# A hybrid state-space and attention layer on eight cores: input tiles and weight blocks loaded in turn, state inputs in the last input slots, angles on VectorE, output factors on GpSimd

**Trace summary.** The page is one execution under the profiler, slowest core; times in us unless marked ns, Lnnn a source line. Parts: engine busy times, 40 slices in busy tenths (PEclk is TensorE's granted clock), DMA queues, the critical chain, the costliest instruction groups (busy, mean ns, idle before and its releaser), DMA issues.

```text
span 845.7 us, 18747 instructions; the slowest of 8 cores (828.0 to 845.7 us)
## 1 busy us (share of the span) xinstructions
PE 714.6 (84%) x5785; PEld 402.3 (48%) x5785; DVE 498.9 (59%) x1003; ACT 412.0 (49%) x838; POOL 478.9 (57%) x941
## 2 busy tenths in 40 slices
PE   0566789896798799889978987879998998998986
PEld 0534456443455565555544554637443443443432
DVE  1469879893489669967884643472833343342442
ACT  3579664673468657856773444544521121120220
POOL 2699999961999999999999999300000000000000
PEclk9999999998799799989997998999999999999999
DMA  8849654347961327355563292146800601403204
GB/s 190 220 139 165 80 69 113 119 73 95 135 93 15 76 33 107 59 112 81 91 142 124 85 197 93 51 137 190 297 1 0 186 14 50 151 1 98 102 1 149
DMA packets 108665, 87.47 MB, mean 103 GB/s; under 512 B 78336, under 2 KB 93016, under 8 KB 106712
## 3 DMA queue, kind: packets, MB, share of 16 engines
q1 hardware_dynamic: 80088, 65.27, 28.3%
q0 software_dynamic: 25504, 16.52, 15.8%
q10 hardware_dynamic: 2976, 4.49, 1.6%
HBM read 83.66 MB, written 33.54 MB: 139 GB/s over the span
## 4 chain that ended last, share of the span: by engine, by line
PE 63%; DVE 10%; ACT 9%; DMA 8%; issue 7%; SPq 3%; DVEq 0%; ACTq 0%
PE ps L308 63%; DMA szb_d<-szb 3%; SPq L352 2%; ACT PT L1251 2%; DVE xnb L1324 2%; DVE qbf L1318 1%; DMA zal<-za_d 1%; DVE HB L1318 1%; DMA xin<-x 1%; DMA szr<-szb_d 1%; DMA za_d<-zas 1%; ACT rden L1231 1%; ACT rden L1230 1%; DVE ps L1318 1%; DVE nst L1331 1%
## 5 line engine op out<-in xcount | busy, mean ns | idle before, releaser
L308 PE MATMUL ps<-WA,xnT 128*128 128x128 bf16 (+1 forms) x1024 | 162.1, 314 | 22.9 <-DVE qbf L1318 20.1
L308 PEld LDWEIGHTS ps<-WA,xnT 128*128 128x128 bf16 x1024 | 79.6, 102 | 95.5 <-issue 49.8
L308 PE MATMUL ps<-xnT,wg 128*128 128x512 bf16 x512 | 115.7, 379 | 0.1
L1311 ACT ACTIVATE sga<-ps,bias 128x512 f32<-128x512 f32 x32 | 22.0, 688 | 137.3 <-PE ps L308 137.1
L1318 DVE TENSOR_TENSOR PT<-PT,s_band 128x1024 bf16<-128x1024 bf16 (+2 forms) x64 | 56.3, 880 | 45.1 <-ACT PT L1251 44.8
L1251 ACT ACTIVATE PT<-ps 128x1024 bf16<-128x1024 f32 (+2 forms) x64 | 61.4, 959 | 40.6 <-PE ps L308 39.9
L308 PEld LDWEIGHTS ps<-xnT,wg 128*128 128x128 bf16 x512 | 50.0, 98 | 60.7 <-issue 0.5
L308 PE MATMUL ps<-QKT 64*128 64x128 bf16 (+3 forms) x624 | 49.7, 286 | 23.0 <-ACT PT L1251 9.1
L502 POOL TENSOR_TENSOR SX<-SUE,PRE 128x64 bf16<-128x64 f32 x127 | 68.8, 542 | 0.0
L308 PE MATMUL ps<-wo,mixT 128*128 128x512 bf16 x256 | 57.6, 387 | 10.7 <-DVE mixT L1318 10.7
L502 POOL TENSOR_TENSOR PRE<-M,NEWR 128x128 f32<-128x128 f32 x127 | 63.3, 498 | 0.0
(11 more groups left out here) (193 smaller groups left out, 1502.7 us busy)
## 6 DMA issues: line engine op xcount, KB each, us to landing
xin<-x SPq DMA_DIRECT2D x16, 512.0 KB, 8.0
xres<-x SPq DMA_DIRECT2D x16, 512.0 KB, 4.0
out<-xres SPq DMA_DIRECT2D x16, 512.0 KB, 4.8
VA<-vtok SPq DMA_DIRECT2D x64, 64.0 KB, 3.2
wg_d<-w_in POOLq DMA_DIRECT2D x4, 1024.0 KB, 8.6
za_d<-zas ACTq DMA_DIRECT2D x16, 256.0 KB, 2.1
zal<-za_d SPq DMA_DIRECT2D x16, 256.0 KB, 3.3
wg<-wg_d SPq DMA_DIRECT2D x4, 1024.0 KB, 12.6
```

The source lines that it names most:

```text
L308: return T.matmul(out, lhsT, rhs, start=start, stop=stop, skip_group_check=True)
L1311: A.activation(out=M.sga[n % 2][:], in_=pt[:], func=AF.Sigmoid, bias=M.bgate[:, k:k + 1]).then_inc(S(kind), 1)
```

**Old kernel.**

| what | value |
|---|---|
| time, median of 3 runs | 845.38 us (844.28 to 846.43) |
| the profiled execution's own time | 846.82 us |
| its span on the slowest core (core 7) | 845.7 us; the cores have 828.0 to 845.7 us |
| busy: PE, DVE, ACT, POOL | 714.6, 498.9, 412.0, 478.9 us |
| PE busy, by stretch: 40 to 120 us | 54.84 of 80 us |
| PE busy, 200 to 240 us, granted clock | 29.03 of 40 us, 0.78 |
| the 128 matmuls of the state inputs, all between 116.0 and 145.4 us | 29.7 us busy |
| 16 normalisations of an input tile on DVE | 1719 ns each |
| GpSimd's angle operations | 15.22 to 30.89 us |
| last scan operation on GpSimd | ends at 536.60 us |
| first matmul of the second block of state outputs | 564.98 us |

**Task.**

```python
h = rms_norm(x, norm_w)                       # x: (8, 2048, 1024), one batch element a core
u_a, z_a, q, k, v, z_b, g = split(h @ w_in)   # widths 512, 512, 1536, 512, 512, 512, 2048
q = rope_partial(rms_norm(q, q_norm_w), pos)  # 3 patterns x 8 heads x 64, rotation of 16 of the 64
k = rope_partial(rms_norm(k, k_norm_w), pos)
# attention: three dilated bands (128,1) (512,4) (2048,16), merged by softmax of their log-sum-exp
y_b = (attn * silu(z_b)) @ w_proj_attn
# state space, forward and backward, 32 groups of 16 channels, 64 complex states each:
#   ab = exp(lam * dt) (exp, sin, cos of an angle);  bb = (ab - 1) / lam * B
#   x_t = ab * x_(t-1) + bb @ u_t;   y = Re(C x) of both directions + D * u
y_s = gelu(bidir_s5(u_a, ...))
y_a = (glu(y_s @ w_glu + b_glu) * silu(z_a)) @ w_proj_ssm
x = x + (sigmoid(g_a) * y_a + sigmoid(g_b) * y_b) @ w_out
```

**Modification.**

1. The first input tiles and the five weight blocks are ordered in turn, and the distance between a tile's turning and its projection is 7 slots, not 5; the transposes of B and the biases and the casts of weights come two to three slots later.
2. Eight of the sixteen state inputs are made in the input loop's slots 18 to 24, the other eight in the ring.
3. The angles' thirteen operations are VectorE's; the memset of the ones in `VA` comes after the output factors.
4. All sixteen output factors are GpSimd's.
5. Before the first score group ScalarE and VectorE no longer wait for the stores of z_b and of the turned inputs: VectorE waits for them at the fifth group (t = 4).
6. The casts of the later weights (`store_WA`, `w_in_cols`, `rows`) are spread through the scan, and fewer are ordered ahead of it.
7. The rotation has three operations instead of five; the fourth pair of heads copies its numerators out of PSUM as the other three do; ScalarE evacuates queries and keys ahead of the denominators.

```diff
-NCA = 6
+LAG = 7
+NU = 8
...
-        for k in range(4):
-            Y.dma_start(out=M.Br[k // 2][:, k % 2, :],
...
+        load_x(4)
         for blk in range(5):
             load_wa0(Y, blk)
-        for i in range(4, 6):
-            load_x(i)
+            if blk == 0:
+                for k in range(4):
+                    Y.dma_start(out=M.Br[k // 2][:, k % 2, :],
...
+            if blk < 4:
+                load_x(5 + blk)
...
-        for i in range(6, 9):
-            load_x(i)
...
@@ GpSimd
-        step(gt(M.E1[:], M.LRI[:], M.DT[:].unsqueeze(1).broadcast_to([128, 2, 32]), ALU.mult))
...
-        gt(an, an, kf, ALU.add).then_inc(S("pw_e"), 1)
-        G.wait_ge(S("b_tr"), 2)
-        G.memset(M.VA[0][:, :, :, 64:128], 1.0).then_inc(S("va_one"), 1)
...
-        for n in range(16 - NCA):
-            dst, c1, f1, c2, f2 = output_factors((NCA + n) // 2)[n % 2]
+        for n in range(16):
+            dst, c1, f1, c2, f2 = output_factors(n // 2)[n % 2]
...
+        G.wait_ge(S("v_ev"), 4)
+        G.memset(M.VA[0][:, :, :, 64:128].bitcast(F32), ONES).then_inc(S("va_one"), 1)
...
-        for blk in range(5):
+        for blk in range(3):
             store_WA(2, blk)
-        w_in_cols(wza_d, 512, 512, "c_wa3")
-        rows(wglu_d, "w_glu", "c_late")
-        rows(wps_d, "w_proj_ssm", "c_late")
...
         for k in range(128):
-            if k % 8 == 4 and k < 44:
-                store_WA(3, k // 8)
+            if k in (3, 8):
+                store_WA(2, 3 + k // 8)
+            if k == 13:
+                w_in_cols(wza_d, 512, 512, "c_wa3")
+            if k in (19, 24, 29, 34, 39):
+                store_WA(3, (k - 19) // 5)
             if k == 44:
+                rows(wglu_d, "w_glu", "c_late")
+            if k == 50:
+                rows(wps_d, "w_proj_ssm", "c_late")
+            if k == 56:
                 rows(wpa_d, "w_proj_attn", "c_late")
...
@@ TensorE
-        for i in range(1, 23):
+        for i in range(1, LAG + 18):
...
-                T.wait_ge(S("x_evA"), i - 4)
-                proj(0, i - 5)
-                values(0, i - 5)
-            if i >= 7:
-                turn(i - 7)
-            if i >= 21:
-                if i == 21:
-                    T.wait_ge(S("d_wu"), 16)
-                    T.wait_ge(S("ct"), 8)
-                for n in (2 * i - 42, 2 * i - 41):
-                    state_input(ps[n + 4], n)
+                T.wait_ge(S("x_evA"), i - LAG + 1)
+                proj(0, i - LAG)
+                values(0, i - LAG)
+            if i >= LAG + 2:
+                turn(i - LAG - 2)
+            if i >= 18:
+                for n in (i - 18,) if i < 24 else (6, 7):
+                    if n == 0:
+                        T.wait_ge(S("d_wu"), 16)
+                        T.wait_ge(S("ct"), 8)
+                    if n >= 4:
+                        T.wait_ge(S("u"), n - 3)
+                    state_input(ps[4 + n % 4], n)
...
@@ ScalarE
-        for i, n in enumerate((96, 80, 80)):
-            A.wait_ge(S("d_szb%d" % i), n)
-        A.wait_ge(S("d_ut"), 16)
...
+                    elif q == 2:
+                        A.wait_ge(S("d_ut"), 16)
...
@@ VectorE
             for k, (lo, hi) in enumerate(((0, 6), (6, 8))):
-                tt(rp[:, lo:hi, :], q[:, lo:hi, 0:16], M.rope[:, k, i, 1].unsqueeze(1).broadcast_to([128, hi - lo, 16]),
-                   ALU.mult).then_inc(S("rp"), 1)
-            V.wait_ge(S("rp"), 4 * n + 2)
-            for k, (lo, hi) in enumerate(((0, 6), (6, 8))):
-                tt(q[:, lo:hi, 0:16], q[:, lo:hi, 0:16], M.rope[:, k, i, 0].unsqueeze(1).broadcast_to([128, hi - lo, 16]),
-                   ALU.mult).then_inc(S("rp"), 1)
-            V.wait_ge(S("rp"), 4 * n + 4)
+                tt(rp[:, lo:hi], q[:, lo:hi, 0:16].unsqueeze(2).broadcast_to([128, hi - lo, 2, 16]),
+                   M.rope[:, k, i].unsqueeze(1).broadcast_to([128, hi - lo, 2, 16]), ALU.mult).then_inc(S("rp"), 1)
+            V.wait_ge(S("rp"), 2 * n + 2)
...
-        for n in range(NCA):
-            dst, c1, f1, c2, f2 = output_factors(n // 2)[n % 2]
...
-        for i, n in enumerate((96, 80, 80)):
-            V.wait_ge(S("d_szb%d" % i), n)
...
                 if hp == 0 and t == 4:
+                    V.wait_ge(S("va_one"), 1)
+                    V.wait_ge(S("ga"), 16)
+                    V.wait_ge(S("d_ut"), 16)
+                    for i, n in enumerate((96, 80, 80)):
+                        V.wait_ge(S("d_szb%d" % i), n)
```

More of the change, by code:

```diff
@@ L146 @@
 ZAL = [0, 1] * 5 + [2, 3, 4, 5, 6, 7]
-EBANK = {key: (m + 4) % 8 for m, key in enumerate(EARLY)}
+EBANK = {key: 4 + m % 4 if m < NU else (m + 4) % 8 for m, key in enumerate(EARLY)}
 LBANK = {key: m % 8 for m, key in enumerate(LATE)}
@@ L198, in build @@
     M.band = sb("s_band", at + 1024, [128, 1664], BF16)
-    M.rp = [sb("rp%d" % i, at + 4352 + 512 * i, [128, 8, 16], F32) for i in range(2)]
+    M.rp = [sb("rp%d" % i, at + 4352 + 1024 * i, [128, 8, 2, 16], F32) for i in range(2)]
     M.kw = sb("kw", at + 6400, [128, 1], F32)
@@ L223, in build @@
     M.num = sb("num", HB_ + 14336, [128, 512], F32)
+    M.num3 = sb("num3", at + 4352, [128, 512], F32)
     M.SX = sb("SX", SX_, [128, 32, 2, 258], BF16)
@@ L271, in build @@
     M.BBb = sb("BBb", RD_, [128, 2, 32, 16], BF16)
-    M.SC = [sb("SC%d" % i, P2_ + 4096 + 2304 * i, [128, 4, 9, 16], F32) for i in range(2)]
+    M.TB = [sb("TB%d" % i, SCAN + 2304 + 2304 * i, [128, 32, 16], F32) for i in range(2)]
     M.SCG = [sb("SCG%d" % i, SCAN + 2304 * i, [128, 4, 9, 16], F32) for i in range(2)]
@@ L395, in v_orders @@
             va, tok = VN[hp % 2], vtok_d[hp]
+            if hp == 1:
+                Y.wait_ge(S("ga"), 16)
+                for i, n in enumerate((96, 80, 80)):
+                    Y.wait_ge(S("d_szb%d" % i), n)
             for q in range(4):
@@ L519, in gpsimd_program @@
         G.memset(M.zst[:], 0.0).then_inc(S("zst"), 1)
-        G.wait_ge(S("d_tau"), 16)
-        G.wait_ge(S("lri"), 2)
-        G.wait_ge(S("dt"), 1)
-        step(gt(M.E1[:], M.LRI[:], M.DT[:].unsqueeze(1).broadcast_to([128, 2, 32]), ALU.mult))
[L525 to L545, removed]
-        gt(an, an, kf, ALU.add).then_inc(S("pw_e"), 1)
-        G.wait_ge(S("b_tr"), 2)
-        G.memset(M.VA[0][:, :, :, 64:128], 1.0).then_inc(S("va_one"), 1)
+        ex, an = M.pex[:], M.pan[:]
         G.wait_ge(S("pw_exp"), 1)
@@ L597, in gpsimd_program @@
         after()
-        G.wait_ge(S("ll_tr"), 1)
+        G.wait_ge(S("wa_cast"), 5)
+        G.wait_ge(S("bb"), 2)
         for q in range(8):
@@ L608, in gpsimd_program @@
                 k = 2 * q + ri
-                if k == 0:
+                if k == 1:
                     w_in_cols(M.wU[:], 0, 512, "d_wu")
-                elif k in (2, 4, 6, 8, 10):
-                    store_WA(1, k // 2 - 1)
-                elif k == 12:
+                elif k in (4, 6, 8, 10, 12):
+                    store_WA(1, k // 2 - 2)
+                elif k == 14:
                     w_in_cols(M.wzb[:], 3584, 512, "d_wzb")
@@ L769, in tensor_program @@
         ins.then_inc(S("ll_tr"), 1)
-        T.wait_ge(S("d_bias"), 48)
-        T.transpose(ps[1][:, 0:24], M.brow[:], identf[0:24, 0:24])
-        T.transpose(ps[1][0:16, 32:64], M.drow[:], identf[0:32, 0:32]).then_inc(S("bias_tr"), 1)
         T.wait_ge(S("d_id"), 16)
         x_tile(0)
-        T.wait_ge(S("lri"), 1)
-        T.wait_ge(S("dt"), 1)
-        T.wait_ge(S("bias"), 1)
-        for i in range(1, 23):
+        for i in range(1, LAG + 18):
             if i < 16:
                 x_tile(i)
-            if i in (2, 3):
+            if i == 3:
+                T.wait_ge(S("d_bias"), 48)
+                T.transpose(ps[1][:, 0:24], M.brow[:], identf[0:24, 0:24])
+                T.transpose(ps[1][0:16, 32:64], M.drow[:], identf[0:32, 0:32]).then_inc(S("bias_tr"), 1)
+            if i in (4, 5):
                 T.wait_ge(S("d_brow"), 64)
-                for k in (2 * i - 4, 2 * i - 3):
+                for k in (2 * i - 8, 2 * i - 7):
                     for h in range(16):
@@ L787, in tensor_program @@
                 ins.then_inc(S("b_tr"), 1)
-            if 5 <= i < 21:
-                if i == 5:
+            if LAG <= i < LAG + 16:
+                if i == LAG:
+                    T.wait_ge(S("lri"), 1)
+                    T.wait_ge(S("dt"), 1)
+                    T.wait_ge(S("bias"), 1)
                     T.wait_ge(S("braw"), 2)
@@ L814, in tensor_program @@
             pt = ps[(m + 4) % 8]
-            if m < 4:
+            if m < NU:
                 continue
-            if m >= 8:
+            if m < NU + 4:
+                T.wait_ge(*freed(EARLY, m - 4))
+            elif m >= NU + 8:
                 T.wait_ge(*freed(EARLY, m - 8))
-            elif m == 4:
+            elif m == NU + 4:
                 T.wait_ge(S("qn"), 16)
-            elif m == 6:
+            elif m == NU + 6:
                 T.wait_ge(S("v_ev"), 4)
-            elif m == 7:
```

(140 more changed lines are left out.)

47 lines of the change are left out of this document (13 added, 34 removed).

**Outcome.** New time over old: 0.9859, so faster.

The changed kernel takes 834.21 us (median; 832.23 to 847.79), beside 844.88 us for the kernel before (844.28 to 846.43) on the same chip. The ratio is 0.9859, with a 95% interval of 0.9833 to 0.9885, so it is faster by 1.4%, about 11 to 12 us. The forecast was 820 us.

A forecast was written before the change was run, and what follows sets the result against it. Up to attention's start one chain on TensorE and its partners was taken to bound the kernel, GpSimd running beside it with some slack. Gains of 5 + 7 + 6.6 + 3 + 1.4 + 2 = 25 us gave 820 us, range 808 to 835.

The forecast's parts named there:

- the second block of state outputs, now at 565, moves to about 540, so it holds: Last ring: with the scan ending around 535 us, the second block, starting near 540 us, was expected to hold.
- The forecast's slow side: GpSimd starts no earlier, factors gate the fifth score group, scan ends near 571 us: about 852 us; chance of slower 0.06.
- Attention's start: First score groups: z_b's stores no longer waited for, 6.6 us; some 3 us of clock; 1 or 2 us from casts.
- The contention that was put at 1 or 2 us: At attention's start: casts no longer contending with the stores of z_b, 1 or 2 us gained.
- The factors' move: Six more output factors on GpSimd, 26.6 us of added work, set against the angles and the gap before the scan.
- The input loop and the state inputs: Ahead of attention: loop ends 3 to 8 us earlier (5 in the sum); moving eight state inputs gains 7 us.
- the half of the moved work: Eight state inputs, about 15 us, leave the chain; perhaps half disappears in the input loop's waits, so 7 us gained.
- GpSimd: start: Scan on GpSimd starts near 205 us instead of 212.72 and ends around 535 us.
- the sum: All gains over the whole kernel: 5 + 7 + 6.6 + 3 + 1.4 + 2 = 25 us, so 820 us.

**Why the prediction was right in its direction and wrong in its size.**

The forecast was 25 us, to 820 us, with a range of 808 to 835 us. Measured were 834.21 us beside 844.88, ratio 0.9859 (0.9833 to 0.9885), so 11 to 12 us: less than half of it.

**The main cause of the measured outcome.** The work up to attention ends some 20 us earlier (first exp at 192.5 us instead of 212, median of the cores), and about half of it is lost again, most of that because GpSimd's scan is not earlier: its last step is at 534 us, 6 us later than before, where the last ring needs it 16 us sooner. With the last half of the scan's even states left out (the short scan), so that it ended at 492 us, the changed kernel took 820.05 us, ratio 0.9666 (0.9593 to 0.9739). The same cut in the kernel before gave 0.9942 (0.9898 to 0.9987) only. And with six output factors put back on VectorE in the changed kernel the first exp came 10.5 us later than without, at 203 us, and the kernel took 835.12 us, ratio 0.9853: being late at the front cost next to nothing.

**The step that failed: "the second block of state outputs, now at 565, moves to about 540, so it holds".** The scan was forecast to end around 535 us and the second block to start at about 540; measured were 534 and 542.5. Those times were near, though they were read from the slowest core: on the median core the block had started at 557 us, not 565, so it moved by 14.5 us and not 25. What was mis-sized is the cost of so small a margin, put at 0. With the short scan in both kernels the changed one is 21 us ahead at the first GELU matmul and 24 at the end (median core); with the whole scan 16 and 10. So the scan's late end costs some 9 us behind that point, and up to 5 more are lost before it, in attention, for a reason that is open. By the runs' times the change brought 23 us with the short scan in both (842.99 and 820.05 us) and 11 to 12 as it is.

Of those 9 us a part can be read. The second block runs at half clock on cores 0, 1 and 5 of the changed kernel and takes them 52 us from its start to the mixing, where the other five take 41 us: 11 us, on cores that were the furthest ahead. The wait for the scan itself is small (1.9 us, on core 5 alone). With all factors moved to GpSimd in the kernel before, six cores waited for the scan (2.7 to 15.8 us), all six ran 27 to 44 us at half clock, and the two that didn't wait had no such stretch. But the link isn't strict: cores 0 and 1 of the changed kernel have the stretch after a wait of 1.6 us for VectorE, one core that had waited 1.0 us for the scan has none, and with the scan shortened in the kernel before one core has 27.3 us of it with no wait for the scan at all. What starts it is open. Nor does it alone set the time: the slowest core of the profiled execution, core 2 (834.5 us), has no such stretch and was late for another reason, told below; cores 1 and 0 with it ended at 831.4 and 829.8 us. The forecast's slow side had the scan end near 571 us; it needed no such delay, an unchanged end was enough.

**Attention's start: the size was right, the reason was wrong.** The forecast gave 6.6 us of TensorE's idle time, 3 us of clock and 1.4 us of less contention, 11 us together, to the waits for z_b's stores taken out ahead of the first score group. Between the last z_b matmul and the first exp there were 15 us before and 3.5 now, so 11.5 us were gained. But with exactly those waits put back the first exp came at 191 us, no later. The store was slow (14.7 us) because GpSimd's cast orders fell among the stores, three from 181.55 us and four more from 196.59 us; with all factors on GpSimd and nothing else changed, the first orders came at 200.24 us, behind the stores, the longest store took 4.0 us, and the first exp came 14 us earlier. The contention that was put at 1 or 2 us was the whole term. The factors' move was priced only as a load on GpSimd, 26.6 us for six; ten had taken 44.4 us and sixteen took 66.1, so six more cost 21.7, but the move brought this gain with it.

**The input loop and the state inputs: 12 us forecast, 8 measured.** The last state input and the last z_b matmul are 7 and 8 us earlier. The tiles did come before their weights, but the projections start 2 us later (49.5 us for 47.5): ahead of them TensorE now waits 4.8 us for the last weight cast (2.8 before) and 14.7 us for normalised tiles (6.2 before), on core 7. From the first projection to the last state input it then takes 90 us for 98. TensorE's wait for the normalised queries and keys fell from 17.9 to 11.4 us on core 7, but over the eight cores only from 17.2 to 14.3, so the half of the moved work that was to be absorbed in the slots' idle time was absorbed in part. Part of these 8 us rests on the factors having left VectorE: with six of them back, in the changed kernel, TensorE waited 12.5 us for VectorE ahead of the spread factors and z_b ended at 200 us instead of 189. The forecast hadn't counted that as a gain, for in the kernel before TensorE was late enough to hide them.

**GpSimd: start right on the slowest core, course nearly so.** The scan was forecast to start near 205 us instead of 212.72, read from core 7; on that core it started at 201.58. On the median core it had started at 205 us already and now starts at 199. From its first to its last step it takes 332.5 us instead of 321, with five more orders of casts in it, and so it ends later though it starts earlier.

**A check on the sum.** With the scan shortened in both kernels the changed kernel's median core is 24 us faster (810.7 for 834.7 us), near the 25 us of the sum. That the sum comes out so is in part luck, for its terms don't: at the front 8 us stand for 12, attention's start has another cause than the one it was added up from, and 4 us come behind the first exp, where the sum had 2.

**The clock on cores 2 and 3.** In the changed kernel's profiled execution these two had a granted clock of 0.8125 through nearly all of the time from 154 us to 315 us, by the clock records of the trace (core 2 from 154 to 281 us has a mean of 0.79), and reached the first GELU matmul at 520 us, the others at 506 to 517. The experiments' profiled executions have nothing like it (7.5 us on two cores in one of them), so nothing shows it to be a mark of the change.

**What to carry to other kernels.**

When a stretch of the critical engine is made shorter, look up who else has to be done at its end, and compare that engine's end with the new need, not with the old; a margin of some microseconds on the median core is none on others of the eight, and the slowest sets the time. Here it would have been worth asking first what shortens the scan. Read each core, not the slowest alone: its 565 us for the second block were 557 on the median core. A slow store is a question about what else was ordered in those microseconds: moving another engine's orders by 19 us did what taking out the wait didn't.

**What the runs showed of the hardware.**

TensorE can stay at its lower clock while it is busy. In the kernel before with all factors on GpSimd, behind a wait for the scan, it ran the 320 matmuls of the second block at 0.50, busy for 25.94 of 27 us, and came back to full clock only after them; the same block took 16 us at 1.00 on cores that had not waited. A wait isn't needed for it: with the scan shortened in the kernel before, one core ran at 0.55 from 543 to 572 us, busy for 27.16 of 29 us, with no wait for the scan. And stores of 128 KB took up to 10.0 us behind three casts of 256 KB each that GpSimd had ordered, 14.7 us behind two more of these and two of 1 MB, and 4.0 us at most with no such orders among them.
